# Neighbourhood attention in pairs of heads on tiles of eight rows by sixteen columns

**Profiler page.** The page is one execution under the profiler, slowest core; times in us unless marked ns, Lnnn a source line. Parts: engine busy times, 40 slices in busy tenths (PEclk is TensorE's granted clock), DMA queues, the critical chain, the costliest instruction groups (busy, mean ns, idle before and its releaser), DMA issues. The chain is left out here.

```text
span 1965.4 us, 36556 instructions
## 1 busy us (share of the span) xinstructions
PE 1614.3 (82%) x15958; PEld 1336.5 (68%) x15958; DVE 887.7 (45%) x1461; ACT 633.3 (32%) x1016; POOL 236.9 (12%) x238
## 2 busy tenths in 40 slices
PE   6389999948999998777784999369999999999960
PEld 1289999946777772566671455068998998998950
DVE  0411343155555554455552334435545555555535
ACT  2411121053444443233222111034534534444421
POOL 0300000001001200432264000300000000000012
PEclk9589999978999999899997999679999999999985
DMA  9530011040010406000004221736666666666536
GB/s 296 37 86 22 22 41 33 20 89 10 10 20 10 151 10 215 29 5 5 4 4 160 69 62 70 235 88 245 225 214 238 227 221 228 219 232 218 197 129 225
DMA packets 134867, 227.07 MB, mean 116 GB/s; under 512 B 49681, under 2 KB 60945, under 8 KB 134577
## 3 DMA queue, kind: packets, MB, share of 16 engines
q1 hardware_dynamic: 120307, 174.36, 28.6%
q0 software_dynamic: 9792, 33.57, 4.6%
q10 hardware_dynamic: 4608, 16.78, 2.1%
HBM read 190.41 MB, written 35.26 MB: 115 GB/s over the span
## 5 line engine op out<-in xcount | busy, mean ns | idle before, releaser
L2250 PE MATMUL psum<-hgT_high,unit_high 128*128 128x256 f32 x1024 | 291.3, 284 | 2.0 <-ACT hgT_high L2160 2.0
L2251 PE MATMUL psum<-hgT_low,unit_high 128*128 128x256 f32 x1024 | 291.2, 284 | 0.0
L2252 PE MATMUL psum<-hgT_high,unit_low 128*128 128x256 f32 x1024 | 291.2, 284 | 0.0
L2205 DVE TENSOR_TENSOR unit_low<-arena,unit_high 128x2048 fp32r<-128x2048 f32 x96 | 214.4, 2288 | 77.6 <-ACT unit_high L2154 77.6
L2250 PEld LDWEIGHTS psum<-hgT_high,unit_high 128*128 128x128 f32 x1024 | 198.0, 193 | 3.0 <-ACT hgT_high L2160 2.4
L2251 PEld LDWEIGHTS psum<-hgT_low,unit_high 128*128 128x128 f32 x1024 | 198.0, 193 | 0.6
L2154 ACT CAST unit_high<-arena 128x2048 fp32r<-128x2048 f32 x96 | 177.2, 1916 | 64.9 <-PEq L2555 55.5
L2252 PEld LDWEIGHTS psum<-hgT_high,unit_low 128*128 128x128 f32 x1024 | 198.0, 193 | 0.0
L592 PE MATMUL psum<-w_high,hT_high 128*128 128x256 f32 (+3 forms) x504 | 143.1, 284 | 11.7 <-DVE w_low L549 11.7
L592 PE MATMUL psum<-w_high,hT_low 128*128 128x256 f32 (+3 forms) x504 | 143.5, 285 | 0.0
L592 PE MATMUL psum<-w_low,hT_high 128*128 128x256 f32 (+3 forms) x504 | 143.3, 284 | 0.0
(11 more groups left out here) (281 smaller groups left out, 2993.7 us busy)
## 6 DMA issues: line engine op xcount, KB each, us to landing
arena<-in_w_gate SPq DMA_DIRECT2D x32, 1024.0 KB, 9.4
arena<-in_w_up SPq DMA_DIRECT2D x32, 1024.0 KB, 5.6
arena<-in_w_down SPq DMA_DIRECT2D x32, 1024.0 KB, 8.1
arena<-in_w_ada SPq DMA_DIRECT2D x12, 2048.0 KB, 8.2
slot_rows<-arena ACTq DMA_DIRECT2D x32, 512.0 KB, 4.5
arena<-in_x_sample SPq DMA_DIRECT2D x16, 512.0 KB, 11.9
w_whole<-in_w_in SPq DMA_DIRECT2D x8, 1024.0 KB, 5.3
slot_rows<-arena POOLq DMA_DIRECT2D x14, 512.0 KB, 8.8
```

Source lines behind the costliest of these rows:

```text
L2205: nc.vector.tensor_tensor(s.unit_low[j % UNIT_X], s.unit_x[j % UNIT_X], s.unit_high[j % UNIT_H].bitcast(F32), ALU.subtract).then_inc(low_d ...
L2250: nc.tensor.matmul(out, w[0], x[0], start=first, stop=False)
L2251: nc.tensor.matmul(out, w[0], x[1], start=False, stop=False)
L2252: return nc.tensor.matmul(out, w[1], x[0], start=False, stop=last)
```

**Timings so far.**

| what | us |
|---|---|
| median of three runs (1962.43 to 1964.38) | 1963.28 |
| the profiled execution | 1967.17 |
| its span, from first to last instruction | 1965.4 |
| attention stage within the span | 429.9 to 735.6 |
| TensorE busy in the span | 1614.3 |

**Computes.**

```
for every latent row r:  r0 = clip(r - 4, 0, 8)
  bias  = rpb[h, r0 + 0..7 - r + 7, clip(col_k - col_q + 15, 0, 30)]     # -inf outside
  bias  = where(col_start(col_q) <= col_k < col_start(col_q) + 16, bias, -inf)
  s_loc = q . k[rows r0..r0+7] * 64**-0.5 + bias                          # 512 keys
  s_ctx = q . k_cache * 64**-0.5                                          # 256 keys
  p     = softmax([s_loc, s_ctx]);  o = p_loc v + p_ctx v_cache
context tokens: dense attention over the 128 context keys
```

**Modification.**

- **Bias.** `rpb_rows`, its copy and the wait for it are gone. The host passes a table `rpb_table` by head and column type (left edge, middle, right edge of the grid) and masks `at_masks` by upper or lower half of the grid and column type. SP loads 24 tables (pair of heads, half, type), each with eight transfers of 16 partitions; POOL subtracts them from the mask (128 by 2 by 384). The 256 cached columns of both heads have a zero bias in the same tile.
- **Units.** A unit is a pair of heads and a tile of eight grid rows by sixteen columns. Its near keys are 12 rows by 32 columns, 384, so 640 scores for each head. There are 4 pairs by 9 units, 36. Scores of both heads lie in three PSUM banks, two sets of them in turn (three pairs before).
- **Values by window.** The values of each window of 32 columns are copied from `v_tm` to `v_window` by 64 transfers from SBUF to SBUF, which all `spread_inverse`, and with it all `mix`, wait for.
- **Score and mix.** The two heads' matmuls alternate: score between the halves of the contracted partitions, mix between the halves of the output partitions.
- **Normalisation.** L829 and L820 are gone. POOL multiplies the identity by the reciprocals of both heads, PE multiplies it by ones, which spreads them over the rows of the mixed result; ACT copies them out, DVE multiplies the mixed result by them.
- **Copies.** ACT copies seven of the ten transposed blocks, DVE three. `mix(u - 1)` stands between `turn(u)` and `score(u + 2)`.
- **qT** is stored by tiles of 8 by 16 in `stage_heads`, with two instructions of ACT for each query tile in place of one.
- **Ends.** `load_late` of block 4 moves into `stage_dn_prepare`. The zeros are set after the window copies, and the 14 stores come after POOL's work for the last unit.

```diff
-            sp.dma_start(d["rpb_rows"].rearrange("r (n w) -> r n w", w=RPB_W),
-                         d["rpb"][0].rearrange("h r w -> (h r) w").unsqueeze(1).to_broadcast([NA_H * 15, RPB_REP, RPB_W])).then_inc(stored, 16)
-            sp.wait_ge(stored, 16)
...
+    s.v_window = view(21604, 4 * 16 * P).rearrange("p (a c r d) -> p a c r d", a=4, c=4, r=4)
+    s.weights = [view(7680 + UNIT_W * i, UNIT_W) for i in range(3)]
+    s.bias = [view(49140 + UNIT_W * i, UNIT_W) for i in range(3)]
+    s.bias_near = [view(49140 + UNIT_W * i - 2 * PAST, 2, KEYS + PAST)[:, :, 2 * PAST:KEYS + PAST] for i in range(3)]
...
+                src = s.bank[j % 4].rearrange("p (a b) -> p a b", a=4)
+                if w == 1 or t == 0:
+                    nc.scalar.activation((s.qT, s.kT)[w][:, :, t * P:(t + 1) * P], src, ACT.Copy, scale=(s.qgain, s.kgain)[w]).then_inc(out, 1)
+                    continue
+                for i in range(2):
+                    at, row = CTX + (t - 1) // 4 * 512, (2 * (t - 1) + i) % 8
+                    dst = s.qT[:, :, at:at + 512].rearrange("p a (c b) -> p a c b", c=4)[:, :, :, row * 16:(row + 1) * 16]
+                    ins = nc.scalar.activation(dst, src[:, :, i * GRID:(i + 1) * GRID].rearrange("p a (c b) -> p a c b", c=4), ACT.Copy, scale=s.qgain)
...
+WINDOWS = (0, 8, 24, 32)
+WINDOW_TYPE = (0, 1, 1, 2)
+LOCAL = 384
+KEYS = LOCAL + PAST
+UNIT_W = 2 * KEYS
...
+    def spans(u):
+
+        return ((0, KEYS), (KEYS, UNIT_W)) if u in table_of else ((0, P), (KEYS + PAST, KEYS + PAST + P))
+
+    def landed(u):
+
+        return s.triple[u % 2][:, P:P + UNIT_W]
...
+    def key_blocks(u, h):
+
+        hp, r, c = units[u]
+        cols = slice(hp * P + h * HEAD, hp * P + (h + 1) * HEAD)
+        if r is None:
+            return [(spans(u)[h][0], s.v_tm[:, 0, cols])]
+        near = [((0, KEYS + PAST)[h] + b * P, s.v_window[:, hp, c, r + b, h * HEAD:(h + 1) * HEAD]) for b in range(3)]
+        return near + [((LOCAL, KEYS)[h] + b * P, s.vc_tm[:, b, cols]) for b in range(PAST // P)]
...
+            def load_table(k):
+                hp, r, ty = tables[k]
+                if k >= 3:
+                    sp.wait_ge(least, 2 * (last_use[k - 3] + 1))
+                else:
+                    sp.wait_ge(zeros_set, 3)
+                for q in range(8):
+                    src = bass.AP(tensor=d["rpb_table"].tensor, offset=(((2 * hp) * 3 + ty) * 16 * 23 + (7 + 4 * (1 - r) - q)) * 32,
+                                  ap=[[23 * 32, 16], [3 * 16 * 23 * 32, 2], [1, LOCAL]])
+                    dst = s.bias_near[k % 3][q * 16:(q + 1) * 16]
+                    sp.dma_start(dst, src).then_inc(bias_in[k % 3], 16)
+
+            def load_windows(which, hps):
+                for c in range(4):
+                    for i in range(4):
+                        at = (i % 2) * GRID + WINDOWS[c]
+                        for hp in hps:
+                            src = s.v_tm[at:at + 32, 1 + i // 2:NT:2, hp * P:(hp + 1) * P]
+                            sp.dma_start(s.v_window[i * 32:(i + 1) * 32, hp, c], src).then_inc(windows_in[which], 16)
+
+            for ty in range(3):
+                sp.dma_start(s.at_mask[0][ty], d["at_masks"][0, ty]).then_inc(masks_in[0], 16)
+            load_table(0)
+            load_windows(0, (0,))
+            load_table(1)
+            load_table(2)
+            load_windows(1, (1, 2, 3))
+            sp.wait_ge(windows_in[0], 16 * 16)
+            sp.wait_ge(windows_in[1], 16 * 48)
+            for ty in range(3):
+                sp.dma_start(s.at_mask[1][ty], d["at_masks"][1, ty]).then_inc(masks_in[1], 16)
+            for k in range(3, len(tables)):
+                load_table(k)
...
+            def spread_inverse(u):
+                pool.wait_ge(inverse, u + 1)
+                if u >= 2:
+                    pool.wait_ge(mixed, 2 * (u - 1))
+                nc.gpsimd.tensor_tensor(s.at_diag[u % 2], s.ident.unsqueeze(1).to_broadcast([P, 2, P]),
+                                        s.at_inv[u % 4].unsqueeze(2).to_broadcast([P, 2, P]), ALU.mult).then_inc(spread, 1)
+
+            for i in range(3):
+                nc.gpsimd.memset(s.bias[i][:, LOCAL:LOCAL + 2 * PAST], 0.0).then_inc(zeros_set, 1)
+            for k in range(PREPARED):
+                prepare(k)
+            pool.wait_ge(windows_in[0], 16 * 16)
+            pool.wait_ge(windows_in[1], 16 * 48)
             nc.gpsimd.memset(s.zero_rows, 0.0).then_inc(zero_set, 1)
+            for u in range(U):
+                spread_inverse(u)
+                for k in range(PREPARED, len(tables)):
+                    if first_use[k] - 3 == u:
+                        prepare(k)
...
+            def weigh(u):
+                for h, (a, b) in enumerate(spans(u)):
+                    act.wait_ge(least, 2 * u + h + 1)
+                    w = s.weights[u % 3][:, a:b]
+                    nc.scalar.activation(w, w, ACT.Exp, scale=-1.0, bias=s.at_nm[u % 4][:, h:h + 1],
+                                         accum_out=s.at_sum[u % 4][:, h:h + 1]).then_inc(weighed, 1)
...
+                n = 7 * P if u in table_of else P
+                nc.scalar.copy(s.weights[u % 3][:, 0:n], landed(u)[:, 0:n]).then_inc(act_out, 1)
...
+                nc.scalar.copy(s.inv_rows[u % 2], s.bank[6 + u % 2][:, P:2 * P]).then_inc(inverse_read, 1)
...
+            def biased_least(u):
+                if u >= 3:
+                    dve.wait_ge(mixed, 2 * (u - 2))
+                if u in table_of:
+                    dve.wait_ge(bias_ready, table_of[u] + 1)
+                for h, (a, b) in enumerate(spans(u)):
+                    dve.wait_ge(scored, 2 * (u + 1))
+                    w, nm = s.weights[u % 3][:, a:b], s.at_nm[u % 4][:, h:h + 1]
+                    if u in table_of:
+                        nc.vector.tensor_tensor_reduce(out=w, in0=landed(u)[:, a:b], in1=s.bias[table_of[u] % 3][:, a:b], scale=1.0, scalar=-NEG,
+                                                       op0=ALU.add, op1=ALU.min, accum_out=nm).then_inc(least, 1)
...
+                a, b = (7 * P, 10 * P) if u in table_of else spans(u)[1]
+                nc.vector.tensor_copy(s.weights[u % 3][:, a:b], landed(u)[:, a:b]).then_inc(dve_out, 1)
...
+                dve.wait_ge(inverse_read, u + 1)
+                nc.vector.tensor_tensor(query(s.o_naT, u), shaped(o[:, 0:P]), shaped(s.inv_rows[u % 2]), ALU.mult).then_inc(mixed_read, 1)
...
+                if u >= 2:
+                    pe.wait_ge(act_out, u - 1)
+                    pe.wait_ge(dve_out, u - 1)
...
+                nc.tensor.matmul(out[:, 0:LOCAL], q[0], keys[half(0)], start=True, stop=True)
+                nc.tensor.matmul(out[:, KEYS:KEYS + PAST], q[1], s.kcT[half(1), hp, :], start=True, stop=True).then_inc(cached_done, 1)
+                nc.tensor.matmul(out[:, KEYS + PAST:UNIT_W], q[1], keys[half(1)], start=True, stop=True).then_inc(scored, 1)
+                cached[0] += 1
+                pe.wait_ge(cached_done, cached[0])
+                nc.tensor.matmul(out[:, LOCAL:KEYS], q[0], s.kcT[half(0), hp, :], start=True, stop=True).then_inc(scored, 1)
...
+                o = s.bank[6 + u % 2]
+                pe.wait_ge(spread, u + 1)
                 pe.wait_ge(act_out, u + 1)
                 pe.wait_ge(dve_out, u + 1)
                 if u >= 2:
                     pe.wait_ge(mixed_read, u - 1)
+                if u == 0:
+                    pe.wait_ge(windows_in[0], 16 * 16)
+                if units[u][0] >= 1:
+                    pe.wait_ge(windows_in[1], 16 * 48)
+                for h in range(2):
+                    nc.tensor.matmul(o[half(h), P:2 * P], s.ones[:, 0:HEAD], s.at_diag[u % 2][:, h, :], start=True, stop=False,
+                                     skip_group_check=True)
+                blocks = [key_blocks(u, h) for h in range(2)]
+                for b in range(len(blocks[0])):
+                    for h in range(2):
+                        at, v = blocks[h][b]
+                        mm = nc.tensor.matmul(o[half(h), 0:P], v, s.weights[u % 3][:, at:at + P], start=False, stop=(b == len(blocks[0]) - 1),
+                                              skip_group_check=True)
+                        if b == len(blocks[0]) - 1:
+                            mm.then_inc(mixed, 1)
...
             for u in range(U):
                 turn(u)
+                if u >= 1:
+                    mix(u - 1)
                 if u + 2 < U:
                     score(u + 2)
-                mix(u)
+            mix(U - 1)
...
+            load_late(sp, s, d, 0)
             load_late(sp, s, d, 1)
             load_late(sp, s, d, 2)
```

More of the change, by code:

```diff
@@ L303, in stage_modulation @@
     squared = sem("n1_squared")
[L304 removed]
+    turned = sem("mod_turned")
     eps_set = sem("eps_set")
@@ L670, in _, with attention_units @@
                 tr.then_inc(turned, 1)
-def query_tiles():
-    out = []
[L676 to L681, removed]
+WINDOWS = (0, 8, 24, 32)
```

(61 more changed lines are left out.)

188 lines of the change are left out of this document (57 added, 131 removed).

**Outcome.** New time over old: 0.9664, so faster.

The changed kernel takes **1899.17 us** (median of four runs, 1895.99 to 1901.72) against 1963.83 for the kernel before, measured beside it: a ratio of 0.9664, interval 0.9637 to 0.9691. The forecast was 1887, range 1856 to 1932. The profiled execution took 1901.72, its span 1899.8; against the profile of before that is 65.5 us less.

What follows compares the result with a forecast made beforehand. PE sets attention's pace before the change, ACT's place in the loop after it. Terms -23.1 + 1.4 - 56.5 + 1.5 = -76.7 us, against the median 1963.28, gave 1886.6, forecast 1887, range 1856 to 1932.

Steps and rivals of the forecast that it cites:

- The copy of rpb: End of the modulation stage: the copy and its wait go, the next stage starts at 50.1 for 73.2 us, -23.1.
- Heads: Heads stage: eight query tiles take two ACT instructions for one, +0.16 us each, +1.4 us.
- Attention: Attention stage: start, steady rate and end together, ending at 679.0 us against 735.55, -56.5 us.
- the start: Start of attention: all mixes wait for 64 window copies; 88 issues at 0.70 us, reciprocals spread by 496.8 us.
- the rate: Steady attention: 5.0 us for a full unit, 32 intervals between scores taking 151.9 us.
- the end: End of attention: 14 stores of zeros after the last spreading, no longer hidden, 20.4 us, plus 0.8 for the barrier.
- What bounds the unit: Attention's steady loop: ACT's copy after both exponentials, not PE, sets 5.0 us a unit; PE waits 0.7 of it.
- The mix does not overlap: Rival, attention's mix: both heads' matmuls run one after the other, 6.0 us a pair unit, +28, 1915 us; chance 0.14.
- Neither overlaps: Rival, attention's score and mix: alternating halves gain nothing, PE needs 6.8 us, about +62, 1949 us; chance 0.10.
- Slow window copies: Rival, start of attention: copies at 2.12 us each bring the first mix 91 us later, 1978 us; chance 0.05.
- dn_prepare: Start of dn_prepare: weight block 4 covered by about 1 us, PE begins at the lower clock; +1.5, between 0 and 5.2.

**Why the prediction was right.**

- **The copy of rpb**, -23.1: measured -22.3 at the second stage's start, and -22 to -24 when taken away alone. The modulation itself ended 0.9 later.
- **Heads**, +1.4: measured +1.2 (the lead falls from 22.3 to 21.1).
- **Attention**, -56.5: measured -54.7. That it is so close is partly luck: of its three terms the start was 9.3 us too dear, the rate 9.0 too cheap and the end 2.2 too cheap. The first mix came 57.6 us after the stage's start, not 66.9: 88 issues at 0.70 each were 24 at 0.48 and 64 at 0.64, 8.9 us less. From the first mix to the last spreading it took 169.4, not 160.4: the unit is 5.30, not 5.0 (0.30 by 22 makes 6.6), and that is the score at 1.61 for the 1.35 of the text; the rest of the loop, 3.65 there, is 3.69. From the last spreading to the next stage it took 24.0, not 21.8.
- **What bounds the unit**: ACT's place in the loop, as the text put it, with 0.91 us of PE waiting for 0.7. The run with ACT's order changed shows it: the same work in another order, and the unit fell from 5.30 to 4.49.
- **The mix does not overlap**, the first rival: it does. Twenty passes are 1.26 us long and twenty of one half after the other 1.97. The rival's length was wrong as well: without the alternation 20 passes cost 1.97 and not the 2.8 that 0.14 each would make, so that even then ACT's loop, which leaves 0.9 us, hides most of the longer mix, and the time stayed (0.9667). The trace differs here from the Trainium skill, "TensorE: Matmul & The Clock Gate", "Part 3: Packing small matmuls", by which a weight load overlaps with matmuls in flight only when their row groups differ: here all row groups are the same, a load lasts 0.137 us, and 20 passes with a load each take 1.26, where 20 loads one after the other would make 2.74. The measurement decides against the "only". The same part of the Trainium skill also names a background weight buffer as a way to load ahead; no run here shows whether that is what happens.
- **Neither overlaps**, 1949: the two runs with heads in turn cost 3 and 39 us, the second at a lower granted clock; score's overlap is worth more than the text gave it. The text priced a column at 1.68 ns by the shortest row; the whole score there, 832 columns in 1.59 us, makes 1.91, and one head after the other measured 2.67 us for 1280 columns.
- **Slow window copies**: 0.64 us, far from the 1.9 from which it decides.
- **dn_prepare**, +1.5: +0.1 in the stage itself (+1.1 in the repeat of the changed kernel, +1.7 with the load alone moved). What the text missed lies behind it: the sum ended with dn_prepare, so it let nothing follow. Up to the scan it was 76.7 against a measured 75.7; then 4.9 us are lost by the output stage and 5.2 by the end, most of the 12 us between 1887 and 1899.17. That the moved load goes with a lower granted clock is shown; by the scan's lengths above it accounts for at most a part of the 4.9, and the 5.2 are unexplained.

**What to carry to other kernels.**

Where two engines hand buffers back and forth, look at the order in which the third one frees them: a copy that frees a buffer belongs ahead of work that nobody waits for yet, and moving it was worth 22 to 26 us here with no work removed. Work that is free beside a long stage is only free as long as its issue stays within it; when a stage gets shorter, stores at its end come into the open first. Price transfers by the issue when they are small, join them, and issue first what the first unit needs.

**What was not expected.**

Joined copies of 256 KB cost 0.86 us an issue, those of 64 KB 0.64. One 2 MB load moved to the head of a stage went with a lower granted clock, 0.94 to 0.91, over the 320 us that follow. Two passes of 384 columns on half the partitions take 0.75 us when the heads follow each other (532.28 to 533.03), 1.95 ns a column where I had taken 1.68; the whole score took 2.67 us so, against 1.61 with the heads in turn.
